# Conformer and pooling decoder on eight cores: the first products of tiles 0 to 2 copied raw and gated later, conditioning blocks spaced further

## Chip, cores and metric

The kernel runs on the 8 cores of one Trainium2 chip (trn2). The metric is the device time of the slowest core in microseconds. Each core has TensorE (matmul, PE), VectorE (DVE), ScalarE (ACT), GpSimd (POOL), SyncE (SP) and 16 DMA engines; POOL and SP issue DMAs from queues of their own, in program order. There is no exchange between cores: each takes 2048 tokens of one sequence and 48 tokens ahead of them.

## The reference

Input x is (2, 8192, 1024), fp32, with one conditioning vector c per sequence. There are two layers; the change lies in layer 0, up to its convolution.

```
mod = silu(c) @ ada_w[i] + ada_b[i]            # 6 vectors of 1024: sh_m, sc_m, g_m, sh_f, sc_f, g_f
h = rms_norm(x, norm_mix_g) * (1 + sc_m) + sh_m
layer 0: u = h @ w1 + b1                       # 1024 -> 2048, halves a and g
         u = a * sigmoid(g)
         u = causal depthwise conv, width 31, + b_dw
         y = silu(layer_norm(u)) @ w2 + b2
layer 1: y = trailing means over 2, 4, 8, 16 tokens minus the token, a linear map per group
x = x + (1 + g_m) * y
h = rms_norm(x, norm_ffn_g) * (1 + sc_f) + sh_f
x = x + (1 + g_f) * (silu(h @ w_gate) * (h @ w_up)) @ w_down
```

The result is rms_norm(x, final_g).

## The kernel before

Channels lie on partitions, in 8 chunks of 128; tokens lie along the free dimension in 5 tiles (`TILES`), the first of 432 columns, the others of 416. `X` is held in SBUF in fp32, everything that TensorE reads is bf16.

One Python function, `order()`, writes a single list of steps. Each of the five engine programs walks the same list and does the steps that are its own, so the list fixes the order on every engine. Semaphores (class `Ev`) give each step a count that other engines wait for.

The steps of the opening, `first_order()`:

- `("mods", b)`: TensorE multiplies block b of `ada_w` (512 of the 6144 outputs) with silu(c), 32 matmuls of one column (L773); VectorE adds the bias (L1132). `("ada", b)` is the load of that block by POOL (L628), 2 MB read, 1 MB written. Blocks 0 and 1 are the shift, 2 and 3 the scale of the mixer, 4 and 5 its gate, 6 to 11 those of the FFN.
- `("sq", "a1", j, c)`: ScalarE squares chunk c of tile j (L985). `("st", "a1", j)`: TensorE sums them with a matrix of 1/1024 (L801). `("rt", "a1", j)`: ScalarE loads a table, takes Ln and Exp (L1013, L1015), and loads the Sigmoid table. `("sc", "a1", j, c)`: VectorE writes the scaled chunk in bf16 to `HA` (L1196).
- The shift of the modulation is not added to `HA`: `("bw", b)` (L784) multiplies `W1` with the shift vector, and VectorE adds `b1` (L1158). So the products need blocks 2 and 3 alone, and the gate after them needs blocks 0 and 1 and `bw`.
- `("pw1", oc, j)`: TensorE makes output chunk oc of tile j, a half in one PSUM bank (L817) and g half in the next (L820), 8 matmuls each. ScalarE takes the sigmoid of the g bank (L1066), VectorE computes (a + bias) x sigmoid to `UV` in bf16 (L1217). There are two such pairs of banks (`pair_banks`), so a product waits in `pair_free` for the gate of the last but one.
- `("mask", c)`: VectorE zeroes the 48 tokens ahead of a sequence's start. `("cm", c, q)`: VectorE writes a quarter of the matrices of the convolution of chunk c (L1233) from `WV`. 
- `("conv", c, g, h)`: TensorE does the convolution (L834), ScalarE writes it back (L1080). Ahead of it SP re-lays chunk c between partitions with eight DMAs (`up_load`, L582), behind it SP stores with eight more (`v_store`, L591). SP goes through `up_load(c)`, `v_store(c - 1)` in turn.

In the first 123 us the list goes: blocks 2 and 3, products (0,0) and (1,0) (`EARLY`) ungated, norm of tile 1, blocks 0 and 1, `bw` 0, the two deferred gates, then oc 0 to 3 of tile after tile, with blocks 4 to 8 between them (`BLOCKS`). Then `base`: oc 4 to 7 over all tiles, with the convolutions, matrices and blocks 9 and 10 hung behind given positions (`after`). The further parts (layer norm, second pointwise product, FFN, layer 1) are not touched.

POOL's queue issues at the start `ada` 2, `ada` 3, `W1[0]`, x tile 1, `ada` 0, `ada` 1, `W1[1]`, x tiles 2 to 4, `WV`, `W1[2]`; x tile 0 is issued by SP. Later loads are issued as the list comes to them; where a step is in `HELD`, POOL first waits for the product just ahead of it. Block 4, 6 and on go to one buffer, `ADA`, and 5 and 7 to `ADA4[0]`.

## Time and profile before

| | us |
|---|---|
| median of two runs | 1369.7 (1369.07 to 1370.34) |
| profiled execution | 1368.67 |
| its span on the slowest core (6) | 1366.8 |
| spans of the eight cores | 1356.4 to 1366.8 |
| TensorE busy on core 6 | 1279.0 |
| VectorE, ScalarE, POOL busy | 695.7, 534.9, 104.6 |

The profile is one execution on the slowest core. Times are us from the first instruction. A busy share is an average over stages; an engine's idle time costs only where the chain of waits passes through it. The opening is the first 123 us, the convolution stretch goes to about 240, the rest is products back to back.

### The profile page before, as it was taken

To read this page: it belongs to the slowest core of one execution; us is meant where nothing else is said; L and a number is where in the kernel's file an instruction comes from. 1 tells how busy PE (TensorE), PEld (TensorE's weight loads), DVE (VectorE), ACT (ScalarE), POOL (GpSimd) and SP (SyncE) were. 2 spreads that over 40 slices of the span, in tenths; PEclk is the share of its full clock that TensorE was granted. 3 is DMA by queue.
4 is the path that set the end of the run, shared out by engine and by line. 5 is a ranking of instruction groups with operands and counts; after the bars stand their busy time and mean duration, and the time that the engine had idled before them with its cause. 6 is when DMAs were issued, how large, how long until landed. Compare 5 with 4: busy or idle time off the path is not lost.

```text
span 1366.8 us, 23842 instructions; the slowest of 8 cores (1356.4 to 1366.8 us)
## 1 busy us (share of the span) xinstructions
PE 1279.0 (94%) x8312; PEld 723.3 (53%) x8312; DVE 695.7 (51%) x1171; ACT 534.9 (39%) x975; POOL 104.6 (8%) x141
## 2 busy tenths in 40 slices
PE   2789987789999999999999999999999999999996
PEld 1446655345555555555555655565555555555553
DVE  1246643656645544443445567675444444444666
ACT  2372477886724311111113778775111111113344
POOL 1000000032110000000001222300000000000000
PEclk9799998799999999999999999999999999999999
DMA  9995782970003208568330005315220403000222
GB/s 197 243 169 88 136 134 45 165 124 1 1 1 48 46 1 129 91 97 132 77 76 1 2 1 93 53 42 93 46 48 1 70 1 56 15 1 7 53 89 100
DMA packets 51025, 94.86 MB, mean 69 GB/s; under 512 B 20448, under 2 KB 42080, under 8 KB 42976
## 3 DMA queue, kind: packets, MB, share of 16 engines
q0 software_dynamic: 17680, 74.51, 31.2%
q1 hardware_dynamic: 33232, 18.83, 5.8%
q8 instruction: 72, 1.18, 0.4%
q14 instruction: 41, 0.34, 0.1%
HBM read 144.11 MB, written 8.39 MB: 112 GB/s over the span
## 4 chain that ended last, share of the span: by engine, by line
PE 78%; DMA 7%; SPq 4%; ACT 4%; DVE 3%; issue 3%; POOL 1%; DVEq 0%; ACTq 0%; POOLq 0%
PE ps L873 22%; PE ps L862 22%; PE ps L888 21%; DMA sb<-adaw 6%; PE ps L848 3%; SPq L582 2%; PE ps L801 2%; PE ps L820 2%; SPq L591 2%; DMA sb<-sb 2%; PE ps L817 2%; PE ps L902 1%; PE ps L773 1%; PE ps L834 1%; DVE sb L1184 1%
## 5 line engine op out<-in xcount | busy, mean ns | idle before, releaser
L1260 DVE SCALAR_TENSOR_TENSOR sb<-ps,sb 128x416 f32<-128x416 f32 (+2 forms) x560 | 350.3, 642 | 60.9 <-PE ps L888 25.1
L862 PE MATMUL ps<-sb 128*128 128x416 bf16 (+2 forms) x1760 | 350.8, 340 | 0.8 <-DVE sb L1254 0.8
L873 PE MATMUL ps<-sb 128*128 128x416 bf16 (+2 forms) x1760 | 351.5, 341 | 0.0
L888 PE MATMUL ps<-sb 128*128 128x416 bf16 (+2 forms) x1760 | 347.3, 337 | 3.0 <-DVE sb L1254 2.2
L1254 DVE TENSOR_TENSOR sb<-ps,sb 128x416 bf16<-128x416 f32 (+2 forms) x220 | 128.7, 585 | 419.2 <-PE ps L873 392.5
L1072 ACT ACTIVATE sb<-ps 128x416 f32<-128x416 f32 (+2 forms) x220 | 111.7, 509 | 581.9 <-PE ps L862 581.6
L873 PEld LDWEIGHTS ps<-sb 128*128 128x128 bf16 x1760 | 168.4, 96 | 144.1 <-issue 1.2
L862 PEld LDWEIGHTS ps<-sb 128*128 128x128 bf16 x1760 | 168.9, 96 | 142.1 <-issue 1.6
L888 PEld LDWEIGHTS ps<-sb 128*128 128x128 bf16 x1760 | 169.6, 97 | 137.9 <-issue 6.2
L985 ACT ACTIVATE sb<-sb 128x416 bf16<-128x416 f32 (+5 forms) x200 | 99.6, 537 | 65.3 <-DVE sb L1260 38.6
L1040 ACT ACTIVATE sb<-sb 128x416 bf16<-128x416 f32 (+2 forms) x120 | 84.8, 729 | 30.9 <-DVE sb L1184 30.7
L817 PE MATMUL ps<-sb 128*128 128x416 bf16 (+1 forms) x320 | 68.0, 352 | 11.2 <-DMA sb<-w 5.8
L1184 DVE TENSOR_TENSOR sb<-sb 128x416 f32<-128x416 f32 (+2 forms) x120 | 72.2, 613 | 9.4 <-ACT sb L1040 8.8
L848 PE MATMUL ps<-sb 128*128 128x416 bf16 (+1 forms) x320 | 65.9, 353 | 8.0 <-ACT sb L1046 6.0
L1217 DVE SCALAR_TENSOR_TENSOR sb<-ps,sb 128x416 bf16<-128x416 f32 (+1 forms) x40 | 26.1, 653 | 83.2 <-ACT sb L1066 83.2
L820 PE MATMUL ps<-sb 128*128 128x416 bf16 (+1 forms) x320 | 65.5, 349 | 0.0
L834 PE MATMUL ps<-sb 128*128 128x258 bf16 (+2 forms) x400 | 42.0, 265 | 13.9 <-DMA sb<-sb 11.0
L801 PE MATMUL ps<-sb 128*128 128x416 bf16 (+3 forms) x240 | 52.1, 360 | 1.7 <-ACT sb L985 1.5
L1066 ACT ACTIVATE sb<-ps,sb 128x416 f32<-128x416 f32 (+1 forms) x40 | 24.2, 607 | 71.7 <-PE ps L820 59.7
L848 PEld LDWEIGHTS ps<-sb 128*128 128x128 bf16 x320 | 31.6, 99 | 38.2 <-issue 14.3
L817 PEld LDWEIGHTS ps<-sb 128*128 128x128 bf16 x320 | 31.1, 100 | 37.2 <-issue 16.9
L773 PE MATMUL ps<-sb 128*128 128x1 bf16 x768 | 22.7, 163 | 28.5 <-DMA sb<-adaw 27.4
(68 smaller groups left out, 725.8 us busy)
## 6 DMA issues: line engine op xcount, KB each, us to landing
sb<-adaw POOLq DMA_DIRECT2D x24, 1024.0 KB, 10.8
sb<-wg POOLq DMA_DIRECT2D x8, 1024.0 KB, 10.3
sb<-wu POOLq DMA_DIRECT2D x8, 1024.0 KB, 16.1
sb<-wd POOLq DMA_DIRECT2D x8, 1024.0 KB, 20.7
sb<-x POOLq DMA_DIRECT2D x4, 1664.0 KB, 56.5
sb<-w POOLq DMA_DIRECT2D x6, 1024.0 KB, 20.2
y<-sb SPq DMA_DIRECT2D x3, 1664.0 KB, 5.6
sb<-sb SPq DMA_DIRECT2D x48, 65.5 KB, 2.9
```

What stands on the lines that cost most here:

```text
L817: e.matmul(pa[:, :n], w[:, kc, jj * 128:(jj + 1) * 128], HA[:, kc, a:a + n], start=kc == 0, stop=kc == NCH - 1)
L820: m = e.matmul(pg[:, :n], w[:, kc, 256 + jj * 128:256 + (jj + 1) * 128], HA[:, kc, a:a + n], start=kc == 0, stop=kc == NCH - 1)
L848: m = e.matmul(cols(bank_of(s), n), W2[:, kc, do * 128:(do + 1) * 128], uv("f0", j, kc), start=kc == 0, stop=kc == NCH - 1)
L862: m = e.matmul(cols(pair_banks(s)[0], n), ring[slot_of(L, p)][0][:, kc, fi * 128:(fi + 1) * 128], uv(k, j, kc), start=kc == 0, stop=kc == ...
L873: m = e.matmul(cols(pair_banks(s)[1], n), ring[slot_of(L, p)][1][:, kc, fi * 128:(fi + 1) * 128], uv(k, j, kc), start=kc == 0, stop=kc == ...
L888: m = e.matmul(bank_of(s)[:, :n], ring[slot_of(L, p)][2][:, fi, do * 128:(do + 1) * 128], z[:, fi, :n], start=fi == 0, stop=fi == nf - 1)
L985: e.activation(cols(sq_buf(k, j)[:, c], n), src, AF.Square).then_inc(act_sq.sem, 1)
L1040: e.activation(dst, src, AF.Identity, bias=sh[:, c:c + 1], scale=gm[:, c:c + 1]).then_inc(act_tb.sem, 1)
L1072: e.activation(sg[:, :n], pair_banks(s)[0][:, :n], AF.Silu).then_inc(act_sg.sem, 1)
L1184: e.tensor_tensor(cols(tb, n), xv(k, j, c), cols(rs_buf(k, j), n), ALU.mult).then_inc(dve_tb.sem, 1)
L1254: e.tensor_tensor(z[:, fi, :n], pair_banks(s)[1][:, :n], SG[PAIR_I[g] % 2][:, :n], ALU.mult).then_inc(dve_z.sem, 1)
L1260: e.scalar_tensor_tensor(xv(k, j, c), cols(bank_of(s), n), gate, xv(k, j, c), ALU.mult, ALU.add).then_inc(dve_x.sem, 1)
```

## The change

It splits the gate from the product for ten of the first products. `RAW` lists them in the order in which they are made: oc 0 to 3 of tiles 0 and 1, oc 0 and 1 of tile 2. Right after such a product both PSUM banks are copied in fp32 to SBUF that is not in use yet (the place of the conv matrices `CM`, of `Z`, `TB`, `UP`): ScalarE copies the g half but for two products (`RAW_G_DVE`), and the a half too for four (`RAW_A_ACT`); VectorE copies the others. `pair_free` waits for these copies. Sigmoid and gate come as a step `glu` of their own, read from the copies, up to two tiles later. Blocks 0 and 1 and `bw` 0 and 1 so move behind products of tile 2. All `glu` steps now have their own numbering of the two `SG` buffers (`SGS`).

`W1[0]` and `W1[1]` are loaded as two halves each, with a semaphore for each, laid out so that a half holds what one oc needs. POOL's queue is reordered: `W1[1]` and x tile 2 ahead of `ada` 0 and 1. `WV` is loaded later, behind the gates of (0,1) and (1,1), as it shares `Z` with their copies. Blocks 4 and 5 stand behind products (1,4) and (3,4), blocks 6 to 10 in `base` behind positions 2, 5, 8, 11 and 15 (`BLOCKS2`), and `ada` 6 to 10 follow each behind the block ahead of it, all in `ADA` but 5. `HELD` keeps two entries.

```
@@ -164,32 +164,38 @@
                   for r in range(3, len(RING))] + [(("wt", 0, 2), ("pw2", NTL - 1, NCH - 1))]
 
 
-EARLY = [("pw1", 0, 0), ("pw1", 1, 0)]
-HELD = {1: ("w1", 3), 5: ("ada", 9), 9: ("w2", 0), 11: ("ada", 10)}
-BLOCKS = {(1, 2): [("mods", 4), ("ada", 6)], (3, 2): [("mods", 5), ("der", 0, "gm"), ("ada", 7)], (1, 3): [("mods", 6), ("ada", 8)],
-          (3, 3): [("mods", 7)], (2, 4): [("mods", 8)]}
+RAW = [(0, 0), (1, 0), (2, 0), (3, 0), (0, 1), (1, 1), (2, 1), (3, 1), (0, 2), (1, 2)]
+RAW_A_ACT = [(2, 0), (3, 0), (2, 1), (3, 1)]
+RAW_G_DVE = [(0, 1), (1, 1)]
+LATER = RAW + [(2, 2), (3, 2)]
+HELD = {1: ("w1", 3), 9: ("w2", 0)}
+BLOCKS = {(1, 4): [("mods", 4), ("ada", 6)], (3, 4): [("mods", 5), ("der", 0, "gm")]}
+BLOCKS2 = {2: [("mods", 6), ("ada", 7)], 5: [("mods", 7), ("ada", 8)], 8: [("mods", 8), ("ada", 9)],
+           11: [("mods", 9), ("der", 0, "ffn"), ("ada", 10)], 15: [("mods", 10)]}
 
 
 def first_order():
 
 
-    nxt = norm("a1", 1)
+    def pw1(oc, j):
+        return [("pw1", oc, j)] + ([("raw", oc, j)] if (oc, j) in RAW else [])
+
+    def glu(oc, j):
+        return [("glu", oc, j)] + ([("mask", oc)] if j == 0 else [])
+
     out = sq("a1", 0) + [("mods", 2), ("st", "a1", 0), ("rt", "a1", 0), ("rc", "a1", 0), ("mods", 3), ("der", 0, "mix")]
-    out += [("sc", "a1", 0, c) for c in range(NCH)] + EARLY
-    out += sq("a1", 1) + nxt[:3] + [("mods", 0)] + nxt[3:] + [("mods", 1), ("ada", 4), ("ada", 5), ("der", 0, "sh"), ("bw", 0)]
-    for t in EARLY:
-        out += [("glu",) + t[1:], ("mask", t[1])]
-    out += [("pw1", 0, 1), ("pw1", 1, 1), ("bw", 1), ("pw1", 2, 0), ("mask", 2)]
-    nxt = norm("a1", 2)
-    out += sq("a1", 2) + [("pw1", 3, 0), ("mask", 3)] + nxt[:2] + [("pw1", 2, 1)] + nxt[2:] + [("pw1", 3, 1)]
-    for j in TILES[2:]:
-        steps = [[("pw1", oc, j)] + BLOCKS.get((oc, j), []) for oc in range(4)]
-        if j + 1 < NTL:
-            nxt = sq("a1", j + 1) + norm("a1", j + 1)
-            out += nxt[:8] + steps[0] + nxt[8:11] + steps[1] + nxt[11:14] + steps[2] + nxt[14:17] + steps[3] + nxt[17:]
-        else:
-            for oc in range(4):
-                out += steps[oc] + [("cm", oc // 2, 2 * (oc % 2) + q) for q in range(2)]
+    out += [("sc", "a1", 0, c) for c in range(NCH)] + pw1(0, 0) + pw1(1, 0)
+    out += sq("a1", 1) + norm("a1", 1)[:2] + pw1(2, 0) + norm("a1", 1)[2:] + pw1(3, 0) + pw1(0, 1)
+    out += sq("a1", 2) + pw1(1, 1) + norm("a1", 2)[:2] + pw1(2, 1) + norm("a1", 2)[2:] + [("mods", 0)] + pw1(3, 1)
+    out += pw1(0, 2) + [("mods", 1), ("ada", 4), ("ada", 5), ("der", 0, "sh")] + pw1(1, 2) + [("bw", 0), ("bw", 1)]
+    n3, n4 = norm("a1", 3), norm("a1", 4)
+    late = [glu(*r) for r in RAW]
+    out += pw1(2, 2) + sq("a1", 3) + glu(2, 2) + n3[:2] + pw1(3, 2) + n3[2:5] + glu(3, 2) + n3[5:]
+    out += sq("a1", 4) + late[0] + late[1] + pw1(0, 3) + n4[:1] + glu(0, 3) + late[2] + late[3] + n4[1:2] + pw1(1, 3) + glu(1, 3)
+    out += n4[2:5] + pw1(2, 3) + glu(2, 3) + n4[5:] + late[4] + late[5] + [("wv",)] + pw1(3, 3) + glu(3, 3) + late[6] + late[7]
+    for oc in range(4):
+        out += pw1(oc, 4) + [t for r in RAW[8 + 2 * oc:10 + 2 * oc] for t in glu(*r)] + glu(oc, 4) + BLOCKS.get((oc, 4), [])
+        out += [("cm", (oc - 1) // 2, 2 * ((oc - 1) % 2) + q) for q in range(2 if oc else 0)]
     base = [(oc, j) for oc in (4, 5) for j in TILES]
     base += [(oc, j) for js in (TILES[:3], TILES[3:]) for oc in (6, 7) for j in js]
@@ -203,13 +209,11 @@
             after[at + q // 2].append(("cm", c, q))
     for at, t in HELD.items():
         after[at].append(t)
-    after[8] += [("mods", 9), ("der", 0, "ffn")]
-    after[15].append(("mods", 10))
     for i, t in enumerate([("xb", j, c) for j in TILES for c in range(NCH)]):
         after[8 + i // 4].append(t)
     for i, (oc, j) in enumerate(base):
         out += [("bw", oc // 2)] if j == 0 and oc % 2 == 0 else []
-        out += [("pw1", oc, j)] + ([("mask", oc)] if j == 0 else []) + after[i]
+        out += pw1(oc, j) + glu(oc, j) + ([("cm", 1, 2), ("cm", 1, 3)] if i == 0 else []) + after[i] + BLOCKS2.get(i, [])
         if i >= 17:
             out += sq("a3", 0)[2 * (i - 17):2 * (i - 16)]
...
@@ -371,7 +376,7 @@
         MEAN_off = HA_off + SLOT + SQ_BYTES
         R_off = carve(2 * SLOT + 320)
         W1_off = [R_off, R_off + NCH * 512 * 2, UV_off + 6 * NT * 2, R_off + NCH * 512 * 2]
-        W1 = [view(o, [NCH, 512], BF16) for o in W1_off]
...
@@ -402,6 +407,9 @@
         Z = [view(Z_off + i * NF * 416 * 2, [NF, 416], BF16) for i in range(2)]
         WV = view(Z_off, [NCH * TAP, PH], BF16)
         SQZ = view(Z_off, [NCH, 416], BF16)
+        RAW_OFF = [CM_off + i * 2 * NMAX * 4 for i in range(4)] + [Z_off + i * 2 * 416 * 4 for i in range(2)]
+        RAW_OFF += [CM_off + 8 * NMAX * 4 + i * 2 * 416 * 4 for i in range(2)] + [TB_off, UP_off]
+        RAWS = {r: view(o, [2, PH * TNB[r[1]]], F32) for r, o in zip(RAW, RAW_OFF)}
         PSB = [ps[:, b * 512:(b + 1) * 512] for b in range(8)]
 
...
@@ -482,7 +494,9 @@
         dve_cen = Ev(sem("dve_cen"), [s for s in of("ln") if s[1] < 2])
         pool_cen = Ev(sem("pool_cen"), [s for s in of("ln") if s[1] >= 2])
         dve_tb = Ev(sem("dve_tb"), TBS)
-        dve_u = Ev(sem("dve_u"), of("pw1"))
+        dve_u = Ev(sem("dve_u"), GLUS)
+        act_raw = Ev(sem("act_raw"), [r + (i,) for r in RAW for i, act in ((1, r not in RAW_G_DVE), (0, r in RAW_A_ACT)) if act])
+        dve_raw = Ev(sem("dve_raw"), [r + (i,) for r in RAW for i, dve in ((0, r not in RAW_A_ACT), (1, r in RAW_G_DVE)) if dve])
         dve_mask = Ev(sem("dve_mask"), of("mask"))
         dve_halo = Ev(sem("dve_halo"), of("halo"))
...
@@ -518,9 +532,9 @@
 
             if i < 4:
                 return ADA4[i], d_ada4[i], 16
-            if i in (5, 7):
-                return ADA4[0], d_ada4[0], 16 * (2 if i == 5 else 3)
-            return ADA, d_ada, 16 * (i - 3 - (i > 5) - (i > 7))
+            if i == 5:
+                return ADA4[0], d_ada4[0], 32
+            return ADA, d_ada, 16 * (i - 3 - (i > 5))
 
         def rs_buf(k, j):
...
@@ -621,7 +635,7 @@
                     L, b = divmod(i, N_ADA_BLK)
                     src = adaw_d[L, b].rearrange("p (k c) -> p k c", k=NCH)
                     if i > 4:
-                        e.wait_ge(pe_mod.sem, pe_mod.at["mods", {5: 0, 6: 4, 7: 5, 8: 6}.get(i, i - 1)])
+                        e.wait_ge(pe_mod.sem, pe_mod.at["mods", {5: 0, 6: 4}.get(i, i - 1)])
                     elif i == 4:
                         e.wait_ge(pe_mod.sem, pe_mod.at["mods", 1])
@@ -630,7 +644,12 @@
                 def w1(b):
                     if b == 3:
                         e.wait_ge(pe_pw1.sem, pe_pw1.at["pw1", 3, NTL - 1])
-                    e.dma_start(out=W1[b], in_=w1_d[b].rearrange("p (k c) -> p k c", k=NCH)).then_inc(d_w1[b], 16)
+                    src = w1_d[b].rearrange("p (h k c) -> p h k c", h=2, k=NCH)
+                    if b < 2:
+                        for h in range(2):
+                            e.dma_start(out=W1[b][:, h], in_=src[:, h]).then_inc(d_w1h[b][h], 16)
+                    else:
+                        e.dma_start(out=W1[b], in_=src).then_inc(d_w1[b], 16)
 
                 def w2(h):
@@ -699,12 +718,12 @@
                 ada(3)
                 w1(0)
                 x_load(1)
+                w1(1)
+                x_load(2)
                 ada(0)
                 ada(1)
-                w1(1)
-                for j in TILES[2:]:
-                    x_load(j)
-                e.dma_start(out=WV, in_=wv_d.rearrange("p (a r) -> p a r", r=PH)).then_inc(d_wv, 16)
+                x_load(3)
+                x_load(4)
                 w1(2)
                 for s in ALL:
                     if s in HELD.values():
@@ -714,6 +733,10 @@
                         ada(s[1])
                     elif s[0] == "w1":
                         w1(s[1])
+                    elif s[0] == "wv":
+                        for r in RAW[4:6]:
+                            e.wait_ge(dve_u.sem, dve_u.at[("pw1",) + r])
+                        e.dma_start(out=WV, in_=wv_d.rearrange("p (a r) -> p a r", r=PH)).then_inc(d_wv, 16)
                     elif s[0] == "w2":
                         w2(s[1])
@@ -756,7 +779,13 @@
                     i = PAIR_I[s]
                     if i >= 2:
                         t = PAIR[i - 2]
-                        if t[0] == "pw1":
+                        if t[1:] in RAW:
+                            for half in range(2):
+                                if t[1:] + (half,) in act_raw.at:
+                                    e.wait_ge(act_raw.sem, act_raw.at[t[1:] + (half,)])
+                                else:
+                                    e.wait_ge(dve_raw.sem, dve_raw.at[t[1:] + (half,)])
+                        elif t[0] == "pw1":
                             e.wait_ge(dve_u.sem, dve_u.at[t])
                         else:
...
@@ -808,16 +841,16 @@
                     w = W1[oc // 2]
                     jj = oc % 2
                     if j == 0:
-                        e.wait_ge(d_w1[oc // 2], 16)
+                        e.wait_ge(d_w1h[oc // 2][jj] if oc < 4 else d_w1[oc // 2], 16)
                     pair_free(s)
                     pa, pg = pair_banks(s)
                     for kc in range(NCH):
                         if oc == 0:
                             e.wait_ge(dve_h.sem, dve_h.at["sc", "a1", j, kc])
-                        e.matmul(pa[:, :n], w[:, kc, jj * 128:(jj + 1) * 128], HA[:, kc, a:a + n],
+                        e.matmul(pa[:, :n], w[:, jj, kc, 0:128], HA[:, kc, a:a + n],
                                  start=kc == 0, stop=kc == NCH - 1)
                     for kc in range(NCH):
-                        m = e.matmul(pg[:, :n], w[:, kc, 256 + jj * 128:256 + (jj + 1) * 128], HA[:, kc, a:a + n],
+                        m = e.matmul(pg[:, :n], w[:, jj, kc, 128:256], HA[:, kc, a:a + n],
                                      start=kc == 0, stop=kc == NCH - 1)
                     m.then_inc(pe_pw1.sem, 1)
@@ -1047,23 +1080,42 @@
                                  scale=pv("lng", c)).then_inc(act_tb.sem, 1)
 
                 def sg_free(s):
-                    i = PAIR_I[s]
+                    i = SGS_I[s]
                     if i >= 2:
-                        t = PAIR[i - 2]
+                        t = SGS[i - 2]
                         if t[0] == "pw1":
                             e.wait_ge(dve_u.sem, dve_u.at[t])
                         else:
                             e.wait_ge(dve_z.sem, dve_z.at[("u",) + t[1:]])
                     return SG[i % 2]
 
+                def raw(s):
+                    r = s[1:]
+                    e.wait_ge(pe_pw1.sem, pe_pw1.at[("pw1",) + r])
+                    pa, pg = pair_banks(("pw1",) + r)
+                    if r not in RAW_G_DVE:
+                        e.copy(RAWS[r][:, 1], pg[:, :ncols("a1", r[1])]).then_inc(act_raw.sem, 1)
+                    if r in RAW_A_ACT:
+                        e.copy(RAWS[r][:, 0], pa[:, :ncols("a1", r[1])]).then_inc(act_raw.sem, 1)
+
                 def sigmoid(s):
                     _, oc, j = s
                     n = ncols("a1", j)
                     sg = sg_free(s)
-                    e.wait_ge(pe_pw1.sem, pe_pw1.at[s])
-                    if j == 0 and oc % 2 == 0:
+                    if s == GLUS[0]:
+                        e.wait_ge(dve_b1.sem, dve_b1.at["bw", 1])
+                    elif j == 0 and oc in (4, 6):
                         e.wait_ge(dve_b1.sem, dve_b1.at["bw", oc // 2])
-                    e.activation(sg[:, :n], pair_banks(s)[1][:, :n], AF.Sigmoid, bias=b1_col(oc, 1)).then_inc(act_sg.sem, 1)
+                    g = pair_banks(s)[1][:, :n]
+                    if (oc, j) not in RAW:
+                        e.wait_ge(pe_pw1.sem, pe_pw1.at[s])
+                    elif (oc, j) in RAW_G_DVE:
+                        e.wait_ge(dve_raw.sem, dve_raw.at[oc, j, 1])
+                        g = RAWS[oc, j][:, 1]
+                    else:
+                        e.wait_ge(act_raw.sem, act_raw.at[oc, j, 1])
+                        g = RAWS[oc, j][:, 1]
+                    e.activation(sg[:, :n], g, AF.Sigmoid, bias=b1_col(oc, 1)).then_inc(act_sg.sem, 1)
 
                 def gate(s):
...
@@ -1214,8 +1266,24 @@
                     _, oc, j = s
                     n = ncols("a1", j)
                     e.wait_ge(act_sg.sem, act_sg.at[s])
-                    e.scalar_tensor_tensor(uv("a1", j, oc), cols(pair_banks(s)[0], n), b1_col(oc, 0),
-                                           cols(SG[PAIR_I[s] % 2], n), ALU.add, ALU.mult).then_inc(dve_u.sem, 1)
+                    a = pair_banks(s)[0]
+                    if (oc, j) in RAW:
+                        a = RAWS[oc, j][:, 0]
+                        if (oc, j) in RAW_A_ACT:
+                            e.wait_ge(act_raw.sem, act_raw.at[oc, j, 0])
+                        else:
+                            e.wait_ge(dve_raw.sem, dve_raw.at[oc, j, 0])
+                    e.scalar_tensor_tensor(uv("a1", j, oc), cols(a, n), b1_col(oc, 0),
+                                           cols(SG[SGS_I[s] % 2], n), ALU.add, ALU.mult).then_inc(dve_u.sem, 1)
+
+                def raw(s):
+                    r = s[1:]
+                    e.wait_ge(pe_pw1.sem, pe_pw1.at[("pw1",) + r])
+                    pa, pg = pair_banks(("pw1",) + r)
+                    if r not in RAW_A_ACT:
+                        e.tensor_copy(RAWS[r][:, 0], pa[:, :ncols("a1", r[1])]).then_inc(dve_raw.sem, 1)
+                    if r in RAW_G_DVE:
+                        e.tensor_copy(RAWS[r][:, 1], pg[:, :ncols("a1", r[1])]).then_inc(dve_raw.sem, 1)
 
                 def mask(s):
...
```

## Rows read from the trace of the kernel before

**Rows 1.** Page, part 1 (busy) and part 2 (granted clock in 40 slices).

```profile
PE 1279.0 (94%) x8312; PEld 723.3 (53%) x8312; DVE 695.7 (51%) x1171; ACT 534.9 (39%) x975; POOL 104.6 (8%) x141
...
PEclk9799998799999999999999999999999999999999
```

**Rows 2.** Windows: stretch, length, busy per engine, PEclk, DMA share, GB/s.

```profile
25.48:122.99 97.51, 78.68 (x673) 44.09 (x674) 44.74 (x83) 41.92 (x76) 2.66 (x5) 0.92 0.92 187
122.99:193.68 70.69, 63.86 (x495) 42.77 (x491) 43.00 (x46) 37.51 (x75) 2.11 (x4) 1.00 0.77 132
193.68:303.00 109.32, 87.31 (x592) 50.66 (x593) 50.48 (x87) 88.47 (x175) 14.31 (x17) 0.86 0.62 107
```

**Rows 3.** Chain of waits: start us, us, what.

```profile
4.34 43.92 DMA sb<-adaw
...
50.04 35.95 DMA sb<-adaw
```

**Rows 4.** Order of time, TensorE: start, us, line, form [idle before <-releaser].

```profile
24.49 0.99 PE L773 MATMUL ps<-sb 128*128 128x1 bf16 x32 [2.42 <-DMA sb<-adaw]
31.32 3.04 PE L817 MATMUL ps<-sb 128*128 128x432 bf16 x8 [5.84 <-DMA sb<-w]
...
41.92 0.94 PE L773 MATMUL ps<-sb 128*128 128x1 bf16 x32 [0.49 <-DMA sb<-adaw]
48.50 0.99 PE L773 MATMUL ps<-sb 128*128 128x1 bf16 x32 [5.64 <-DMA sb<-adaw]
...
76.24 0.34 PE L817 MATMUL ps<-sb 128*128 128x416 bf16 x1 [0.23 <-DVE sb L1196]
...
81.19 1.57 PE L801 MATMUL ps<-sb 128*128 128x416 bf16 x8
82.60 1.57 PE L817 MATMUL ps<-sb 128*128 128x416 bf16 x8
84.00 1.57 PE L820 MATMUL ps<-sb 128*128 128x416 bf16 x8
...
122.18 0.94 PE L784 MATMUL ps<-sb 128*128 128x1 bf16 x32
122.99 1.62 PE L817 MATMUL ps<-sb 128*128 128x432 bf16 x8
```

**Rows 5.** Order of time, ScalarE, norm of tile 1.

```profile
35.69 3.62 ACT L985 ACTIVATE sb<-sb 128x416 bf16<-128x416 f32 x8 [10.73 <-DMA sb<-x]
...
41.58 0.61 ACT L1013 ACTIVATE sb<-ps,sb 128x416 f32<-128x416 f32 x1 [0.75 <-PE ps L801]
```

**Rows 6.** Page, part 5: form, count | busy, mean ns | idle before.

```profile
L1072 ACT ACTIVATE sb<-ps 128x416 f32<-128x416 f32 (+2 forms) x220 | 111.7, 509 | 581.9 <-PE ps L862 581.6
```

**Rows 7.** Order of time, VectorE: scaling, one product, two conv matrix pieces.

```profile
43.07 4.59 DVE L1196 SCALAR_TENSOR_TENSOR sb<-sb 128x416 bf16<-128x416 f32 x8
...
59.03 0.65 DVE L1217 SCALAR_TENSOR_TENSOR sb<-ps,sb 128x416 bf16<-128x416 f32 x1 [4.74 <-ACT sb L1066]
...
121.28 2.88 DVE L1233 TENSOR_TENSOR sb<-sb 128x1280 bf16<-128x1280 bf16 x2
```

**Rows 8.** DMA issues of 138 to 143.9, 177 to 184.7: count, KB, us to landing.

```profile
sb<-sb SPq DMA_DIRECT2D x8, 65.5 KB, 3.0
...
sb<-sb SPq DMA_DIRECT2D x8, 65.5 KB, 8.3
```

**Rows 9.** Order of time, queue of SP.

```profile
114.76 11.11 SPq L582 DMA_DIRECT2D sb<-sb  x16
...
138.02 5.91 SPq L582 DMA_DIRECT2D sb<-sb  x8
...
177.03 7.53 SPq L582 DMA_DIRECT2D sb<-sb  x8
```

**Rows 10.** Order of time, TensorE, before conv 3 and conv 5.

```profile
163.77 2.37 PE L834 MATMUL ps<-sb 128*128 128x258 bf16 x20 [1.81 <-DMA sb<-sb]
...
193.68 4.03 PE L834 MATMUL ps<-sb 128*128 128x258 bf16 x20 [5.02 <-DMA sb<-sb]
```

33 lines of the change are left out of this document (22 added, 11 removed).

## The prediction

> **What bounds the kernel now.** I read the page first: TensorE is busy 94% of the span, and its granted clock dips visibly only in the second, seventh and eighth of 40 slices [rows 1]. So time can be won only where TensorE stands. The stretches then say where: of the 97.5 us between the block `mods` 3 and the first product of tile column 4 it is busy for 78.7, partly on a halved clock, with DMA share 0.92; the convolution stretch behind it loses 6.8 of 70.7 [rows 2]. The chain of waits names what ends last early on: loads of conditioning weights, 43.9 and 36.0 us long [rows 3]. What ought to be seen in TensorE's order of time is a wait of 5.8 us for `W1[0]`, one of 5.6 for the load of block 1, and products at half the column rate behind them (3.04 us for eight matmuls of 432 columns that need 1.62 later) [rows 4].
>
> The pure work of that stretch, at full rate: a product of 416 columns is two groups 1.40 apart, 2.81 us; one of 432 columns by its width 2.92; a statistic 1.41; a conditioning or bias block 0.81 [rows 4]. Sixteen, four, four and ten of them (45.0 + 11.7 + 5.6 + 8.1) make 70.4 us of 97.5: 27.1 us are lost.
>
> **Loads.** The queue of POOL delivers in order; a 1024 KB load takes 6.2 to 6.8 us (24.49 to 31.32, ADA 0 at 41.9, ADA 1 at 48.5 [rows 4]) and an x tile 4.4 (31.3 to 35.7, where ScalarE begins the squares of tile 1 [rows 5]). The new order therefore lands: `W1[0]` halves at 28.0 and 31.3, x1 35.7, `W1[1]` halves 39 and 42, x2 47, ADA 0 53, ADA 1 60, x3 64, x4 69, `W1[2]` 76, ADA 4 82, ADA 5 88. Halves don't stand in the trace: from half of 6.8 us each to no gain (31.3) for the first; I take half, since two transfers of one size took equal times. POOL's two extra issues come while the loads ahead of them keep the DMA engines busy until 24.5, which hides them; without that cover they would delay the queue by their own length.
>
> **Raw copies, each with a wait.** Ten products get twenty copies, 12 on ScalarE, 8 on VectorE. No such copy is there before; ScalarE's reads of PSUM into fp32 take 0.51 in the mean [rows 6] and 0.61 at this place [rows 5], VectorE's 0.65 [rows 7], so 0.51 to 0.65; I take 0.61 and 0.65, the ones at this place. A gain is excluded, because they are extra. They lie beside TensorE, except where they stand ahead of squares on ScalarE's queue: the copies of (0,0) and (1,0) hold the squares of tile 1 until product (1,0) is done, and an empty step for (0,1) holds those of tile 2 in the same way. Behind squares stands the whole chain to the first scaled chunk: 7.4 us (35.69 to 43.07) [rows 5, 7].
>
> **Replay of the opening.** VectorE scales tile 0 until 30.9, so (0,0) runs 28.0 to 34.2 on the slow clock, (1,0) to 37.1. Squares 1: 37.7 to 41.3 (before 35.7 to 39.3), statistic done 41.6, scaled chunks 44.2 to 48.8. Meanwhile (2,0), (3,0) fill 41.6 to 47.4, (0,1), (1,1) reach 53.3. Squares 2: 50.6 to 54.2, chunks 57.0 to 61.6; under them (2,1), `mods` 0, (3,1), then (0,2), `mods` 1, (1,2), both bias blocks, (2,2) run without a gap to 72.0, statistic 3 to 73.4, (3,2) to 76.2. Now the norm is late: squares 3 only begin behind the copy of (1,2), at 68.2, and with `glu` (3,2) in the middle of the chunks the last chunk is ready at 81.7; (0,3) ends at 83.3. The same for tile 4, milder, because (1,3), (2,3), (3,3) cover: (0,4) ends at 97.7, `bw` 2 at 109.0. Lost against pure work: 2.5 (wait to 28.0), 3.3 (first product), 3.1 (until 41.6), 4.3 (tile 3), 0.4, 1.3 and 0.5 (pairs and tile 4) = 15.4. With three conditioning blocks fewer here the work is 67.9, so 25.5 + 67.9 + 15.4 = 108.8, against 123.0: **14 us earlier**, of which 11.8 are waits removed and 2.4 are blocks 6, 7 and 8, only put off.
>
> VectorE carries the deferred gates (0.65 each) and 1.44 us for each piece of conv matrix [rows 7]; it gets `WV`, now issued behind the gates of (0,1) and (1,1) at about 97.5, by 104.5 (640 KB at 6.4 us per 1024 KB, plus 3.0 to land, as an unhindered copy [rows 8]), where the first piece wants it at 102.5. The stall of 1.5 us stays off TensorE, whose next pair is free at 107.7, needed at 109.0. SP's first shift load goes out at 101.7 (before 114.8 [rows 9]) and, at 7 us under a load, its last copy lands at 114.5, just when the first conv wants it: no margin.
>
> **The convolution stretch.** SP is the second chain: 130 to 196 it issues almost without a gap, ten batches of eight, like the last two of this group, each 6 to 7.5 us, and conv c+2 waits for conv c through it [rows 9]. That is why TensorE stands 1.81 us before conv 3 and 5.02 before conv 5 [rows 10]. Two blocks of the three come ahead of conv 3 (1.6 us, against 1.81 of idle), the third ahead of conv 5 (0.8 against 5.02): mostly covered; without the idle they cost 2.4. But two more weight loads now run in this stretch, and a single buffer, so each is issued behind its block. A copy of the shift lands after 3.0 us with no load in flight and after 8.3 with one [rows 8]. Taking 8.3 for every batch, in times of before: load 2 ends issue at 143.9, lands 152, wanted 149.7 (stall 2.3); load 3 lands 166 (conv 3 before 163.8); load 4 isn't waited for; load 5 is issued by 185.3 and lands 194 to 196 (before 193.7). From below the extra is 0, from above the 2.4 of the blocks plus such a stall of 5.3 (8.3 less 3.0) at conv 2 and 4 each, 13.0. I take 2.3, the late end for load 5, because that row is the nearest: it already lands under a load.
>
> **Sum.** 14.1 gained, 2.3 given back: 11.8. Behind conv 5 every wait is on work of the same chain, so nothing is given back. Against the profiled execution (1368.7 us, a span of 1366.8 and 1.9 around it) 1356.9; that run lies 1.0 under the median of 1369.7, hence **1358 us**.
>
> **The clock, where rule and trace must be weighed.** Between 37.1 and 41.6 TensorE only does the statistic's matmuls, one each time a square is ready. Before, 1.81 us of idle left the next group at full rate and 5.02 us halved it (4.03 for what takes 2.37) [rows 10], but matmuls that followed VectorE's chunks 0.56 apart left the rate full [rows 4]; the last row is the nearest, so I keep the full rate. The Trainium skill, "TensorE: Matmul & The Clock Gate", Part 1, says the gate follows recent busyness and halves the clock after idleness; by that rule products (2,0) and (3,0) would run partly halved. The halved case costs 2.8 us on them (twice 3.04 less 1.62 [rows 4]), 2.0 of it behind the next norm: the result is 1360 and it is part of rival 1.
>
> **Rivals.** 1. *The norm chain becomes the bound* (the wait moves from loads to ScalarE's order), with the halved clock: 2.0 from the clock and about 2 us later for each of tiles 3 and 4, so 8 us in the opening, 2.3 given back: 1364. For it: squares of tiles 1 to 3 each stand behind a product. Against: x tiles 3 and 4 are there 4 and 8 us early. Chance 0.24.
> 2. *The new slack reaches further*: SP's queue was the limit at conv 5, and with TensorE and copies in better phase the 1.81 and half of 5.02 go too, nothing given back: 14.1 + 3 = 17 us, 1353. Against: the DMA load of the stretch rises. 0.14.
> 3. *Slower than before*: the copies of the shift, in a stretch that now issues six weight loads instead of four, turn from 3.0 to 8.3 us at each of conv 2 to 5 in series: 4 x 5.3 = 21.2 us, plus the 2.4, against 14.1: 1379. It decides once the convs' lateness is above 11.7 in sum. For it: each conv waits through SP on the one two before. Against: two of these four had the lateness already. 0.07.
> 4. *It doesn't do what it says*: half loads bring nothing, TensorE waits for raw copies instead of loads; 1368 to 1370. Against: in the replay no pair of banks but one (0.4 us) keeps TensorE waiting. 0.05.
> My forecast (own range 1354 to 1362) 0.50.
>
> **Range and chances.** 1352 to 1367 takes in the forecast, rival 1 and most of 2. About what a measurement of this kernel can tell from no change is 2%, 27 us: faster would need under 1342, all of the 27.1 lost us back; slower needs three times rival 3's balance. Faster 0.02, same 0.96, slower 0.02.
>
> **What would show it.** First product at 28; one gap near 38 to 41 and one near 77 to 82; no wait for ADA 0 or 1; (4,0) begins at 109; conv 3 and 5 some 12 us earlier than before, with copies landing in 7 us or more. Wrong if (4,0) begins after 113, or if conv 5 is less than 8 us earlier while (4,0) is 14.

## The result and the profile after

The changed kernel takes 1365.85 us (median of 32 runs; 1370.64 for the kernel before beside them): ratio 0.9968, 95% interval 0.9956 to 0.998. It is some 4.4 us faster (2.7 to 6.0), where 12 were forecast. The ratios here leave out runs in which one die was slowed by a lower clock on all its cores, but not those in which a pair of cores was. The profiled execution took 1365.69 us.

The page of after, parts 1 and 2, answering to [rows 1]:

```profile
PE 1285.6 (94%) x8312; PEld 723.0 (53%) x8312; DVE 700.5 (51%) x1179; ACT 541.4 (40%) x987; POOL 105.5 (8%) x143
...
PEclk9989998899999999999999989999999999999999
...
PE 81%; DMA 5%; ACT 4%; DVE 3%; issue 3%; SPq 2%; POOL 0%; DVEq 0%; ACTq 0%; POOLq 0%
```

The last line is part 4, the chain's shares by engine. The number of matmuls is unchanged, yet TensorE is busy 6.6 us longer: a matmul on a lower clock counts as busy for longer, and the two pages are of different cores. Now the same two stretches as in [rows 2], on core 7, the slowest of this execution (length, busy per engine, granted clock, DMA share, GB/s):

```profile
24.46:112.36 87.90, 80.43 (x577) 41.50 (x577) 45.05 (x82) 47.87 (x88) 2.13 (x4) 0.93 0.83 173
112.36:186.29 73.93, 67.98 (x590) 45.87 (x588) 42.43 (x50) 36.77 (x73) 3.18 (x6) 0.98 0.92 161
```

The opening is 9.6 us shorter than 97.51, with three blocks less in it. The convolution stretch, up to conv 5, is 3.2 us longer than 70.69, and its DMA share rises from 0.77 to 0.92. The places in TensorE's order of time that decide:

```profile
26.33 4.19 PE L850 MATMUL ps<-sb 128*128 128x432 bf16 x8 [1.87 <-DMA sb<-w]
...
37.27 3.58 PE L834 MATMUL ps<-sb 128*128 128x416 bf16 x8 [1.21 <-ACT sb L1018]
40.68 2.74 PE L850 MATMUL ps<-sb 128*128 128x432 bf16 x8
...
80.29 0.34 PE L850 MATMUL ps<-sb 128*128 128x416 bf16 x1 [1.67 <-DVE sb L1248]
80.85 2.76 PE L850 MATMUL ps<-sb 128*128 128x416 bf16 x5 [0.23 <-DVE sb L1248]
83.40 2.98 PE L853 MATMUL ps<-sb 128*128 128x416 bf16 x8
86.18 2.15 PE L834 MATMUL ps<-sb 128*128 128x416 bf16 x8
...
112.36 1.62 PE L850 MATMUL ps<-sb 128*128 128x432 bf16 x8
...
143.08 2.37 PE L867 MATMUL ps<-sb 128*128 128x258 bf16 x20 [2.92 <-DMA sb<-sb]
...
159.21 3.93 PE L867 MATMUL ps<-sb 128*128 128x258 bf16 x20 [2.31 <-DMA sb<-sb]
```

Between the first product and conv 0 no wait for a load from memory is left on any core, and on this core that product starts 5 us earlier than in [rows 4]. The wait of 1.67 us in the middle of product (0,3) is the one that the replay had at this place; what it hadn't is what follows: the eight matmuls of line 853 take 2.98 us and not 1.57. The same stands earlier: the first half of product (2,0), at 40.68, takes 2.74 us and not 1.62. (4,0) begins at 112.36, forecast 109. Conv 2 and conv 3 wait for the shift's copies.

**The account over all cores.** One core is a poor measure here, for single waits fall on different cores. So this table has the mean of the eight cores of a profiled execution: start of conv 0, of conv 5, of the first FFN product, end of the span; and the ratio of the timed runs.

```
kernel            conv 0  conv 5  5 less 0    FFN     end   ratio (95% interval)
before             129.5   192.4      62.9  290.2  1363.0
after              118.1   185.1      67.0  281.9  1356.7   0.9968 (0.9956 to 0.998)
after_again        118.0   187.5      69.5  283.9  1357.1   0.9966 (0.9953 to 0.9979)
null (= before)    132.0   194.7      62.7  292.1  1365.0   1.0003 (0.9985 to 1.0022)
spaced_only        127.9   199.4      71.5  296.3  1369.4   1.0021 (1.0007 to 1.0035)
blocks_early       125.3   192.4      67.1  289.6  1361.2   1.0002 (0.9986 to 1.0018)
halves_joined      119.5   187.6      68.1  284.6  1358.1   0.9991 (0.9982 to 1.0)
no_ada7to10        118.0   178.3      60.3  274.0  1347.8   0.9877 (0.9855 to 0.9898)
before_no9_10      129.5   187.3      57.8  283.3  1356.6   0.9949 (0.9936 to 0.9963)
w2_late            118.2   183.4      65.2  286.8  1363.0   1.0005 (0.9979 to 1.0031)
norm_ahead         114.4   182.0      67.6  279.0  1352.5   0.9912 (0.9894 to 0.9931)
norm_again         114.1   181.2      67.1  277.8  1350.9   0.9946 (0.9929 to 0.9963)
norm_w2late        113.2   177.8      64.6  280.8  1356.7   0.9946 (0.9921 to 0.9971)
norm_shift         113.1   179.4      66.3  276.6  1347.3   0.9897 (0.9883 to 0.9912)
```

After gains 11.4 us at conv 0, 6.1 at conv 5 (mean of its two executions, 186.3), 7.3 at the FFN and 6.1 at the end, set against the one execution of before. Executions of one kernel differ too: null is the kernel before once more, and its conv 0 comes 2.5 later. Against the mean of before and null the gains are 12.7, 7.3, 8.2 and 7.1. So the gain of the opening is known to a microsecond or so; what the stretch gives back is the same either way, 5.3 or 5.4.

### The profile page after: what moved, and what is told of

Read it like the earlier page. It is cut to its first block, busy times and chain, and to the rows that moved or that the text cites. A ratio compares the mean times of both kernels' runs of the same rounds, so it can differ in the third digit from the quotient of the medians.

```text
span 1363.8 us, 23901 instructions; the slowest of 8 cores (1352.3 to 1363.8 us)
## 1 busy us (share of the span) xinstructions
PE 1285.6 (94%) x8312; PEld 723.0 (53%) x8312; DVE 700.5 (51%) x1179; ACT 541.4 (40%) x987; POOL 105.5 (8%) x143
## 4 chain that ended last, share of the span: by engine, by line
PE 81%; DMA 5%; ACT 4%; DVE 3%; issue 3%; SPq 2%; POOL 0%; DVEq 0%; ACTq 0%; POOLq 0%
PE ps L906 22%; PE ps L895 21%; PE ps L921 21%; PE ps L881 3%; PE ps L850 3%; PE ps L853 3%; PE ps L834 3%; DMA sb<-adaw 2%; PE ps L867 2%; DMA sb<-w 2%; DMA sb<-sb 1%; SPq L596 1%; PE ps L935 1%; PE ps L802 1%; DVE sb L1236 1%
## 5 line engine op out<-in xcount | busy, mean ns | idle before, releaser
L906 PEld LDWEIGHTS ps<-sb 128*128 128x128 bf16 x1760 | 168.8, 96 | 145.0 <-issue 2.7
L895 PEld LDWEIGHTS ps<-sb 128*128 128x128 bf16 x1760 | 169.0, 96 | 142.2 <-issue 1.6
L921 PEld LDWEIGHTS ps<-sb 128*128 128x128 bf16 x1760 | 169.7, 97 | 138.1 <-issue 6.3
L850 PE MATMUL ps<-sb 128*128 128x416 bf16 (+1 forms) x320 | 69.6, 354 | 5.7 <-DVE sb L1248 2.6
L881 PE MATMUL ps<-sb 128*128 128x416 bf16 (+1 forms) x320 | 66.4, 355 | 8.0 <-ACT sb L1079 6.0
L853 PE MATMUL ps<-sb 128*128 128x416 bf16 (+1 forms) x320 | 66.3, 352 | 0.0
L881 PEld LDWEIGHTS ps<-sb 128*128 128x128 bf16 x320 | 31.7, 99 | 38.4 <-issue 14.4
L850 PEld LDWEIGHTS ps<-sb 128*128 128x128 bf16 x320 | 30.7, 99 | 34.8 <-issue 14.5
L1301 DVE TENSOR_TENSOR sb<-sb 128x1280 bf16<-128x1280 bf16 x32 | 46.2, 1483 | 2.3 <-DMA sb<-wv 2.3
L853 PEld LDWEIGHTS ps<-sb 128*128 128x128 bf16 x320 | 32.1, 100 | 27.3 <-issue 2.9
L867 PEld LDWEIGHTS ps<-sb 128*128 128x128 bf16 x400 | 34.0, 101 | 22.3 <-issue 16.8
```

Of the source, the lines that this page charges most:

```text
L850: e.matmul(pa[:, :n], w[:, jj, kc, 0:128], HA[:, kc, a:a + n], start=kc == 0, stop=kc == NCH - 1)
L853: m = e.matmul(pg[:, :n], w[:, jj, kc, 128:256], HA[:, kc, a:a + n], start=kc == 0, stop=kc == NCH - 1)
L867: m = e.matmul(bank_of(s)[:, :hi - lo], CM[c % 2][:, g * NM + m_].rearrange("p a r -> p (a r)"), buf[:, g, lo - b0 - m_:hi - b0 - m_], sta ...
L881: m = e.matmul(cols(bank_of(s), n), W2[:, kc, do * 128:(do + 1) * 128], uv("f0", j, kc), start=kc == 0, stop=kc == NCH - 1)
L895: m = e.matmul(cols(pair_banks(s)[0], n), ring[slot_of(L, p)][0][:, kc, fi * 128:(fi + 1) * 128], uv(k, j, kc), start=kc == 0, stop=kc == ...
L906: m = e.matmul(cols(pair_banks(s)[1], n), ring[slot_of(L, p)][1][:, kc, fi * 128:(fi + 1) * 128], uv(k, j, kc), start=kc == 0, stop=kc == ...
```

## The experiments

My theory after the result, called theory 1 below: the opening paid about as replayed but for a halved clock at tile 3, and the convolution stretch gives back twice the forecast, because each conditioning load in flight makes the shift's copies late. Its rivals: the stretch is bound by SP's issue rate and no load matters; or the gain is only spread unevenly over the cores.

**null.** No edit.

> The kernel before, unchanged, run as a kernel of its own. Every theory: ratio 1.000 within 0.002. It gives what the changed kernel's runs lack: the spans of all eight cores of many executions, so the mean over the cores (1363.0 in the one profile) and the gap from it to the slowest core (3.8 us there) can be set beside those of the changed kernel (1358.4 and 5.6 us over its undisturbed runs). If the gap is 4 us or less here, some 1.5 us of the lost gain is spread between cores.

Measured: 1.0003. Over 11 runs the mean of the cores is 1364.6 us and the slowest core 5.5 above it. For the changed kernel these are 1358.4 and 5.6 (27 runs), and 1356.8 and 5.6 in the job of after_again, against 1362.1 and 5.0 for before in that job. So in the one job that has both kernels the spread explains some half a microsecond, and as the main cause that rival is out. It isn't nothing, as the gap of before itself was 5.5, 5.0 and 3.9 in three jobs.

**after_again.** No edit to the changed kernel.

> The changed kernel unchanged, beside the runs of before of the same job. Every theory: ratio 0.9968 within 0.002 (some 4.4 us faster). It gives its mean over the cores in the same job as its neighbours: if the opening's 12 us arrive but for the stretch's 4, the mean of cores is 7 to 8 us under before's 1364.6; if 2 us more are lost behind the stretch, 6.

Measured: 0.9966. In one job the mean of the cores falls by 5.4 us and the slowest by 4.8, nearest to the second case of the expectation and a little under it. Its profiled execution is 6.3 earlier than that of before at the FFN and 5.9 at the end.

**spaced_only.** The new places of the blocks alone, in the kernel before:

```
-BLOCKS = {(1, 2): [mods 4, ada 6], (3, 2): [mods 5, ada 7], (1, 3): [mods 6, ada 8], (3, 3): [mods 7], (2, 4): [mods 8]}
+BLOCKS = {(1, 4): [mods 4, ada 6], (3, 4): [mods 5]}
+BLOCKS2 = {2: [mods 6, ada 7], 5: [mods 7, ada 8], 8: [mods 8, ada 9], 11: [mods 9, ada 10], 15: [mods 10]}
```

> The kernel before with only the new places of the conditioning blocks 4 to 10 and one buffer for 6 to 10; no raw copies, no halves, old order of loads. Theory 1: three blocks less ahead of (4,0), so it starts 2 to 4 us earlier (119 to 121 on core 6), given back by conv 5 to more lateness of the shift's copies under six loads; the end from 1 us earlier to 3 us later. Theory 2 (spacing alone is the gain): 3 us or more earlier at the end.

Measured: 1.0021, slower. Conv 0 is 1.6 earlier than in before (4.1 than in null), conv 0 to conv 5 8.6 longer, 71.5. Theory 1 had only the 2 to 4 us of the opening given back; the stretch here loses more than in the changed kernel (67.0 and 69.5) with the same blocks and loads in it, and no run shows why. The wait ahead of conv 5 on the slowest core of that execution, against 5.02 in [rows 10]:

```profile
199.46 4.46 PE L833 MATMUL ps<-sb 128*128 128x258 bf16 x20 [6.42 <-DMA sb<-sb]
```

Spacing the blocks alone doesn't gain; it costs.

**blocks_early.** The counterpart: raw copies and all else of the change, blocks 4 to 7 among the products of tiles 3 and 4 (block 8 behind position 2), the second buffer back.

```
-BLOCKS = {(1, 4): [mods 4, ada 6], (3, 4): [mods 5]}
-BLOCKS2 = {2: [mods 6, ada 7], 5: [mods 7, ada 8], 8: [mods 8, ada 9], 11: [mods 9, ada 10], 15: [mods 10]}
+BLOCKS = {(1, 3): [mods 4, ada 6], (3, 3): [mods 5, ada 7], (1, 4): [mods 6, ada 8], (3, 4): [mods 7]}
+BLOCKS2 = {2: [mods 8, ada 9], 8: [mods 9, ada 10], 15: [mods 10]}
```

> The changed kernel with blocks 4 to 8 put back among the products of tiles 3 and 4 and with the second buffer for blocks 5 and 7, so the convolution stretch issues four weight loads as before the change and not six. Theory 1 (the two more loads make the shift's copies late): conv 0 starts 2 us later than in the changed kernel (119 to 120), but convs 2, 3 and 5 wait less, conv 5 starts 2 us earlier or the same, the end comes 2 to 4 us earlier (about 1362). Theory 2 (the loads don't matter, only the place of the three blocks does): conv 5 and the end within 1 us of the changed kernel (1366).

Measured: 1.0002, a miss for both theories: on the slowest core nothing of the gain is left, in the mean of the cores 2.1 us (the slowest stands 7.7 above the mean here). Conv 0 comes at 125.3 and not at 119 to 120. TensorE's order on the slowest core shows why:

```profile
111.48 1.57 PE L853 MATMUL ps<-sb 128*128 128x416 bf16 x8
117.73 0.98 PE L802 MATMUL ps<-sb 128*128 128x1 bf16 x32 [4.68 <-DMA sb<-adaw]
```

With tiles 0 to 2 done early, TensorE reaches block 7 before its load has landed and stands 4.68 us. In the mean of the cores such waits take 4.5 us of the opening. So this kernel tests first the place of the blocks, and shows that deferral and spacing need each other: all but the spacing gives 1.0002, the spacing alone 1.0021, together 0.9968.

It says something of the loads too, and against theory 1 as I had put it. It issues four loads between conv 0 and conv 5, as before, yet the stretch takes 67.1 us where the work alone (counted as for the next run) is 58.6: 8.5 us lost, as much as the changed kernel loses with six (6.8 and 9.3 in its two executions). What it has in common with the changed kernel is that loads overlap. The table has the copies that SP issued from 100 us to conv 5, all eight cores, by how many loads of POOL's queue were in flight while they were: how many copies, and the median us from issue to landing.

```
                 no load      one         two          three
before           307, 2.5     359, 6.4     71,  7.0    none
after             98, 2.8     390, 5.8    192,  8.4    33, 11.8
blocks_early     290, 2.6     187, 4.9    206, 11.5    27, 14.6
no_ada7to10      393, 2.6     293, 5.7     34,  8.7    none
```

In before (core 6) the load of half of W2 is in flight from 170.4 to 182.5 and that of block 10 from 181.3 to 191.8, nearly one behind the other; in after (core 6) block 9's runs from 159.7 to 168.3 and that of W2 from 162.6 to 175.0, and in blocks_early (core 0) from 165.9 to 176.6 and from 168.8 to 182.6. So the number of loads alone doesn't give the price. The rows fit a reading by which one load makes copies late and two that lie together for long make them later still; before hardly shows it (6.4 and 7.0), as its loads overlap only for a moment. No run parts the overlap from the number, so this stays a reading.

**no_ada7to10.** The loads of blocks 7 to 10 left out of the changed kernel (the counts that wait for them lowered to match; the blocks are computed from stale weights).

```
 def ada(i):
+    if i in (7, 8, 9, 10):
+        return
```

> The changed kernel without the loads of conditioning blocks 7 to 10 (the blocks are multiplied with what is in the buffer, so the FFN's shift, scale and gate of layer 0 are not the reference's). Two weight loads are left in the convolution stretch instead of six. Theory 1 (the loads make the shift's copies late): convs 2, 3 and 5 start without a wait worth naming, conv 0 to conv 5 takes 61 to 63 us instead of 67.0 in the mean of the cores (work alone 60.0), and the end comes 4 to 6 us earlier than the changed kernel (about 1360). Rival (SP's issue rate is the bound): conv 0 to conv 5 stays at 66 or more, end within 1 us.

Measured: 0.9877; conv 0 to conv 5 60.3 us. The work alone is twelve products (34.1), ten halves of a conv at 2.21 (22.1), four blocks and a bias block (4.0): 60.2. On the slowest core TensorE has no wait over 0.5 us between 110 and 200, and SP's queue has holes:

```profile
129.66 5.98 SPq L596 DMA_DIRECT2D sb<-sb  x8
135.80 5.26 SPq L605 DMA_DIRECT2D sb<-sb  x8
...
171.89 5.12 SPq L605 DMA_DIRECT2D sb<-sb  x8
179.05 5.93 SPq L596 DMA_DIRECT2D sb<-sb  x8
```

Batches are as short as 5.1 us, and between 177.0 and 179.1 SP waits. So its issue rate isn't the bound; that rival falls. The four loads cost 7.9 us at conv 5 and 9.5 at the end (mean of the cores of the timed runs, 1356.8 to 1347.2), more than theory 1's 4 to 6.

**before_no9_10.** The same on the kernel before, with the two loads 9 and 10.

```
 def ada(i):
+    if i in (9, 10):
+        return
```

> The kernel before without the loads of conditioning blocks 9 and 10 (blocks multiplied with what the buffer holds, so the FFN modulation of layer 0 is not the reference's): two weight loads in the convolution stretch instead of four. It prices the loads the kernel before already had. Theory 1: its conv 0 to conv 5 goes from 62.8 to 58 to 59.5 (work alone 57.6), the end 3.5 to 5 us earlier; then the changed kernel's two more loads cost the difference to its own 8 us, 3 to 4 us, the part my sum had at almost nothing. Rival (the loads of before were free and only the new ones cost): conv 0 to conv 5 within 1 us of 62.8.

Measured: 0.9949; conv 0 to conv 5 57.8 against 62.9, with 57.8 of work (three blocks less than above). Both kernels then run the stretch at its work with two loads left. So the loads cost before 5.1 us at conv 5 and 6.6 at the end, after 7.9 and 9.5. The changed kernel's two added loads, and the new places of the others, cost 2.8 at conv 5.

**w2_late.** One load moved out of the stretch, nothing left out.

```
-HELD = {1: ("w1", 3), 9: ("w2", 0)}
+HELD = {1: ("w1", 3), 14: ("w2", 0)}
```

> The changed kernel with one load, the first half of W2, issued behind product position 14 instead of 9, past conv 5. Theory 1: five loads instead of six before conv 5, none together with that of block 9; the wait before conv 5 (3 to 7 us on half of the cores) falls below 2, conv 0 to conv 5 takes 64 to 65 us instead of 67.0, the end 1.5 to 3 us earlier. Rival (not the loads): no change at conv 5, end within 1 us.

Measured: the stretch behaves nearly as theory 1 says, 65.2, but the end doesn't: 1.0005. On core 0, TensorE and VectorE behind conv 5:

```profile
202.78 3.37 PE L867 MATMUL ps<-sb 128*128 128x154 bf16 x25 [5.89 <-DVE sb L1184]
```

```profile
199.57 0.17 DVE L1311 COPY sb<-sb 128x32 bf16<-128x32 bf16 x1 [5.84 <-DMA sb<-sb]
199.67 2.89 DVE L1301 TENSOR_TENSOR sb<-sb 128x1280 bf16<-128x1280 bf16 x2
202.48 0.15 DVE L1184 TENSOR_TENSOR sb<-ps,sb 128x4 f32<-128x4 f32 x1
```

The moved load now meets the copies of chunk 6. VectorE waits 5.84 us for them to take their halo, and behind it stands the bias of block 10, whose bank conv 6 needs; on all eight cores TensorE waits for that bias, 7.1 us in the mean, against 1.9 and 0.9 in the two executions of the changed kernel. The lateness has moved, not gone; conv 5 to the FFN takes 103.4 us and not 97.

The ratio and the end in the table still make it look worse than the move is. Windows of TensorE's clock behind it, core 4 and then core 6 of the same execution, columns as above:

```profile
320.00:340.00 20.00, 20.00 (x98) 10.28 (x97) 13.89 (x23) 12.36 (x22) 6.82 (x7) 0.81 0.00 0
```

```profile
320.00:340.00 20.00, 20.00 (x115) 10.88 (x114) 14.26 (x24) 13.82 (x27) 8.05 (x8) 1.00 0.00 1
```

Cores 4 and 5 were granted 0.81 of the clock for most of 215 to 376 us and end at 1375.0 and 1371.5; the other six end at 1359.6 in the mean. Four of the eleven timed executions have such a pair of neighbouring cores. The seven without lie 3.4 us under before in the mean of the cores, and 1.9 above after_again. So the move costs some 2 us where theory 1 had a gain of 1.5 to 3: a miss, but two thirds of the change's gain are still there. Whether the moved load brings the pairs about isn't settled; in this job no execution of after_again or of before has one.

**norm_ahead**, and **norm_again** with the same program. The squares of tile 3 go behind product (0,2), its statistic ahead of (2,2), root and first chunks ahead of the gate of (2,2); tile 4 a step earlier likewise. Two of the deferred gates move with them.

```
-pw1(2, 2) + sq3 + glu(2, 2) + n3[:2] + pw1(3, 2) + n3[2:5] + glu(3, 2) + n3[5:]
+pw1(0, 2) + sq3 + ... + pw1(1, 2) + bw 0, 1 + n3[:1] + pw1(2, 2) + n3[1:6] + glu(2, 2) + n3[6:] + sq4 + pw1(3, 2) + glu(3, 2)
```

> The changed kernel with the squares of tile 3 put behind product (0,2) and its statistic ahead of (2,2), tile 4 likewise a step earlier; everything else as changed. Theory 1 (the norm of tile 3 and the halved clock behind it hold TensorE near 77 to 87): the gap of 1.67 us and the slow groups behind it go, (4,0) starts 4 to 6 us earlier than 112.4, conv 0 near 113 to 114, and about 3 to 5 us of it reach the end (1361 to 1363). Rival (SP's queue is the bound of the convolution stretch, so nothing won ahead of it arrives): conv 0 earlier, but conv 5 and the end less than 1.5 us earlier.

> norm_ahead once more, as the base of norm_shift in the same job and with more runs: ratio 0.991 within 0.002, conv 0 near 114.4 in the mean of the cores, conv 0 to conv 5 near 67.6.

Measured: 0.9912 and 0.9946 in two jobs; in the second the mean of the cores is 10.1 us under before. Conv 0 comes 3.8 us earlier than after (114.25 in the mean of both). The granted clock tells the larger part of the reason. Windows of after (core 7) and then of norm_ahead (core 6), each the slowest of its execution, columns as above:

```profile
77.00:80.00 3.00, 1.35 (x6) 0.37 (x4) 2.20 (x4) 2.99 (x6) 0.00 (x0) 1.00 1.08 169
80.00:84.00 4.00, 3.25 (x8) 0.94 (x9) 3.77 (x8) 3.44 (x8) 0.00 (x0) 0.57 0.99 174
84.00:88.00 4.00, 4.00 (x15) 1.77 (x14) 1.74 (x5) 1.16 (x3) 0.00 (x0) 0.58 0.41 78
88.00:92.00 4.00, 4.00 (x24) 2.24 (x23) 1.62 (x4) 3.86 (x6) 0.00 (x0) 1.00 0.00 0
```

```profile
77.00:80.00 3.00, 2.77 (x16) 1.30 (x15) 2.45 (x5) 3.00 (x7) 0.00 (x0) 1.00 1.03 164
80.00:84.00 4.00, 4.00 (x25) 2.21 (x23) 2.75 (x6) 3.52 (x7) 0.00 (x0) 1.00 1.01 168
84.00:88.00 4.00, 4.00 (x25) 2.21 (x24) 1.30 (x3) 3.61 (x6) 0.00 (x0) 1.00 0.81 147
```

After the slack at 77 to 80 the changed kernel runs near half of 2.4 GHz for most of 8 us (0.57, 0.58); with the norm ready in time the clock stays at 1.00. That holds for all cores: from 80 to 84 us the granted clock is 0.50 to 0.89 on the eight cores of after, 1.00 on the eight of norm_ahead. The run takes away the wait as well as the low clock, so the two have to be told apart by their size. From 76 to 95 us the mean core of after loses 3.0 us to a lower clock (the length times the share of the clock that wasn't granted; 2.1 in after_again) and stands idle for 2.8 (3.2); in norm_ahead and norm_again it is 0.1 and 0.0, and 1.5 twice. So two to three microseconds are the clock and 1.3 to 1.7 the wait, less 0.5 to 0.8 of low clock that now comes near 110.

The rival of this run, that nothing won ahead of SP's queue arrives, falls: the 3.8 us are there at conv 5 (4.7) and at the FFN (4.5).

**norm_w2late.** norm_ahead with the edit of w2_late.

> The kernel norm_ahead (12 us faster than before, ratio 0.9912) with the first half of W2 issued behind position 14. Theory 1: 2 to 3 us faster than norm_ahead, ratio 0.989 to 0.990. Rival (SP's issue rate is the bound, so less load changes nothing): ratio 0.991 to 0.992.

Measured: 0.9946, 7.2 us in the mean of the cores; without the two executions that have a pair of cores on the lower clock, 8.1, less than norm_again's 10.1 and norm_ahead's 11.5: a miss, for the reason that w2_late shows (TensorE waits 6.7 us for the bias of block 10 in the mean). Its stretch is again short, 64.6. Its end in the table, 1356.7, holds such a pair too (cores 6 and 7, 1369.4 and 1365.1).

**halves_joined.** The first product of each pair waits for both halves.

```
-e.wait_ge(d_w1h[oc // 2][jj], 16)
+e.wait_ge(d_w1h[oc // 2][0], 16)
+e.wait_ge(d_w1h[oc // 2][1], 16)
```

> The changed kernel with the first product of each of W1[0] and W1[1] waiting for both halves; loads as changed. By my sum: the first product starts at 31 instead of 27, of which squares 1, behind product (1,0), lose 3 and the norm of tile 1 with them; conv 0 2.5 to 3.5 us later, the end 2 to 3 us later than the changed kernel (ratio 0.9985). Rival (the first products only fill time in which TensorE waits for the norm anyway): conv 0 and end within 1 us.

Measured: first product at 30.4 in the mean of the cores (27.5 in after), ratio 0.9991, so the halves are worth some 3 us at the end, taken between ratios of different jobs; in the one profile conv 0 is only 1.4 later and the end 1.2. The first case in direction; the size lies between.

**norm_shift.** norm_ahead with the blocks placed so that load 6 runs in the empty window that 88 to 92 shows above (DMA share 0.00):

```
+BLOCKS = {(1, 3): [mods 4, ada 6], (3, 3): [mods 5], (1, 4): [mods 6, ada 7]}
+BLOCKS2 = {2: [mods 7, ada 8], 6: [mods 8, ada 9], 10: [mods 9, ada 10], 15: [mods 10]}
```

> norm_ahead with blocks 4, 5 and 6 behind products (1,3), (3,3) and (1,4), and 7 to 10 behind positions 2, 6, 10 and 15, in the single buffer, so that the load of block 6 runs while the DMA engines are idle (88 to 95) and one load less is issued between conv 0 and conv 5. Theory 1 (price by loads in the stretch, 10 us for four of them at the end): conv 0 comes 0.8 later for one more block ahead of it, conv 0 to conv 5 2 to 3 us shorter, the end 1.5 to 2 us earlier than norm_again (ratio 0.990). Rival (what counts is whether a block waits for its load, as in blocks_early): no gain or 1 to 3 us slower, with a wait for a conditioning load ahead of conv 0.

Measured: 0.9897 (0.9883 to 0.9912), the fastest of those that leave nothing out, 14 us under before. In the same job its mean of the cores is 1347.5 against 1352.0 for norm_again. Conv 0 didn't come later but 1.0 earlier, conv 0 to conv 5 0.8 to 1.3 shorter, where 2 to 3 were expected: theory 1 in sign only. Of the end's gain 1.2 to 2.4 us are there at the FFN. From the FFN to the end the profiled execution takes 1070.8 us, where norm_again and norm_ahead took 1073.0 and 1073.4; TensorE loses 5.2 us to a lower clock there against 6.5 and 7.0. Nothing in the edit reaches that part, so this share of the gain isn't shown to be the load's.

## Why the prediction was wrong

**The replay of the opening** held in its order and its waits. The forecast had conv 0 14.1 us earlier; it came 11.4 earlier than in before, 12.7 than in the mean of before and null. The first product began at 26.3 to 28.2 (forecast 28.0), and (4,0) at 112.0 in the mean of the cores (forecast 109). Squares 1 held TensorE near 37 to 41 (1.2 us, and a statistic of 3.58 us whose matmuls come one by one with the squares). Behind the first product neither a product nor a conditioning block of the opening waited for a load, and the 1.67 us inside (0,3) are the chunk that waits for the gate of (3,2). Raw copies were shorter than I took: 0.51 and 0.59 us.

**The step that failed there is the clock.** I kept the full rate at 37 to 41, because matmuls that followed VectorE's chunks had left it full before ([rows 4]), and I didn't ask the same question at 77 to 82 at all. It failed at both places. At the first, half of (2,0) took 2.74 us for 1.62 on core 7, 1.1 of the 2.8 that I had priced for the halved case. At the second, on core 7, the last scaled chunk came at 82.95 (replay 81.7), because squares 3 began at 69.5 and not 68.2. From there the next product half took 1.4 us more than at full rate and the statistic behind it 0.6, so (4,0) was 2 us later by the clock at this place alone. norm_ahead takes that place away and conv 0 comes at 114.4, where the sum had its copy landing at 114.5; as it is another order of steps, that the numbers meet is in part luck. The rule of the Trainium skill, "TensorE: Matmul & The Clock Gate", Part 1, that I set against my row was the better guide: the trace agrees with it (granted clock 0.57 and 0.58 behind the slack at 77 to 80). The halved clock was part of rival 1, but only at the first place and as the lesser case.

**The term "2.3 given back" was mis-sized.** The convolution stretch gave back 5.3 (62.9 to 68.2). I let the idle ahead of convs 3 and 5 swallow the three moved blocks (2.4). But that idle is lateness of copies behind loads: with the loads gone, both kernels run the stretch at their work, 57.8 and 60.2. So the 2.4 of work are paid in full, and the lateness grew on top by 2.8 to 2.9. That the idle didn't shrink because each block also issues the next load later is my reading; no run holds the loads still and moves the work alone. The mechanism, copies made late by loads in flight, was right; after has batches that land after more than 8.3 us:

```profile
sb<-adaw POOLq DMA_DIRECT2D x1, 1024.0 KB, 10.5
sb<-w POOLq DMA_DIRECT2D x1, 1024.0 KB, 13.5
sb<-sb SPq DMA_DIRECT2D x8, 64.5 KB, 11.3
```

(issues between 159 and 170 on core 7: a block's load, the half of W2, and a batch of copies beside them.) I took 8.3 for one load in flight and 3.0 for none. Both rows of [rows 8] are mixed: during the first a load was in flight until 140.4, and during the second another joined at 181.3. By the table above one load gives 5.8 and two give 8.4, up to 16.0 for a single copy, and the changed kernel has two at once far more often than before. A second load beside the first is what the sum had left out.

**That nothing is given back behind conv 5** held up to the FFN (6.1 at conv 5, 7.3 there). Of 6.1 us at the end in the profiled executions, the timed runs keep 5.4 in the mean of the cores and 4.4 to 4.8 in the slowest. From the FFN to the end before takes 1072.8 us and the changed kernel 1074.8 and 1073.2, of which TensorE loses 7.3, 8.8 and 7.3 to a lower clock: 1.5 of the 2.0 that go missing there in the first execution are the clock, most of all on core 7, the slowest (12.7). That is of the size of the difference between two executions.

Of the rivals, rival 1 (norm chain and clock, 1364) is the nearest to 1365.85, but by a sum that didn't come about: it had 6 us lost in the opening and 2.3 in the stretch, and the runs have 1.4 to 2.7 and 5.3. Rival 2 is out: the slack didn't reach further. Rival 3 had the right mechanism and too high a price, 21.2 us more lateness where the runs have 2.8. Rival 4 is out. The signs of being wrong that the prediction gave weren't met as written: (4,0) began at 112.0 in the mean, inside 113, and was 11.8 us earlier, not 14; conv 5, at 6.1 to 7.3, was under the 8. So the sum, 14.1 less 2.3 = 11.8, ought to have read 14.1 less 2.7 for the opening, less 5.3 for the stretch: 6.1 at conv 5 against before (14.1 less 1.4 less 5.4, 7.3, against the mean of before and null).

## What to carry to other kernels

Idle time ahead of a late transfer is no cover for work moved there if the same move adds transfers or delays them; price the stretch by leaving the loads out, in both kernels, and compare each with its work alone. Look at which loads are in flight together rather than at how many there are. Where a replay shows TensorE slack of a few microseconds with single matmuls trickling in it, ask at each such place what a halved clock behind it would cost, not only at the first. And when work is pulled forward, look for what it now reaches too early: here a conditioning load, which undid the gain until it was spaced.

## What the runs showed of the hardware

Copies of some 65 KB between partitions landed in 2.8 us with no load in flight, 5.8 beside one and 8.4 beside two (medians of after, eight cores), and a stretch with 7.9 us of such lateness lost all of it when four loads went. Moving one load by five products took 1.8 us or more out of the stretch (67.0 and 69.5 to 65.2) and put 5 us or more to where the next copies were wanted (5.84 us at VectorE on core 0). The granted clock fell to 0.57 for 80 to 84 us on core 7 behind 3 us in which TensorE was busy for 1.35, and on that core stayed low until near 88. Cores 4 and 5 of w2_late were granted 0.81 over most of 215 to 376 us while the other six had 1.00 at 320 to 340, and ended 12 and 15 us behind the mean of the six.
